# Moving the output-gate product of an mLSTM stage from GpSimd to VectorE, and loading its two factors together

## The chip, the core and the metric

The kernel runs on one core of one Trainium2 chip. A core has a matrix engine (TensorE, in the rows PE for its matmuls and PEld for its weight loads), a vector engine (VectorE, DVE), a scalar engine (ScalarE, ACT), a general engine (GpSimd, POOL) and a queue engine (SyncE, SP) that here only issues transfers (DMAs) between the off-chip memory and the on-chip buffers. Each engine carries out its own list of instructions in the order in which the program gave it, and waits at counting semaphores for the others. The metric is the device time of one execution in microseconds (us), the median of several runs.

## The reference

One encoder layer is computed for two sequences, of 1024 and 512 tokens, with a model width of 1024. A normalised input is projected to many columns; from them come two branches, an mLSTM with 4 heads of width 256 in both directions and a grouped attention with 16 heads. The part that matters here is the end of the mLSTM branch:

```python
qm, km, vm = to_heads(q_m), to_heads(k_m) * (DH_M ** -0.5), to_heads(v_m)
h_f = _mlstm_dir(qm, km, vm, ig[0], lf[0])
h_b = flip(_mlstm_dir(flip(qm), flip(km), flip(vm), flip(ig[1]), flip(lf[1])))
h_mem = (h_f + h_b).transpose(0, 2, 1, 3).reshape(B, S, W_M)
y_m = (h_mem * jax.nn.sigmoid(o_m.astype(f32)) * jax.nn.silu(z_m.astype(f32))).astype(x.dtype) @ w_mo
```

The memory output `h_mem` is multiplied by two gates, sigmoid(o) and silu(z), before the projection `w_mo`. The gates are 1536 x 1024 numbers each, in float32.

## The kernel before

The program has six stages with a barrier between them: `project` (the input projection, until about 1330 us of the span), `prepare_gates`, `mlstm` (about 1350 to 1646 us), `rotate`, `attend` and `finish`. Only `mlstm` is touched. Every large product is made of three matmuls of split operands: a "high" part that ScalarE makes by a copy, and a "low" part, the remainder, that VectorE makes by a subtraction.

`mlstm` works through 12 units. A unit u is one head and one chunk of 512 tokens (the chunks of a head in the order 2, 0, 1), and has four blocks of 128 tokens. A block n takes these steps: VectorE makes the arguments of the decay (L907), ScalarE its exponentials (L824 to L831), TensorE the scores (`scores`, into m_scr), VectorE the weighted scores (L918, L922), ScalarE their high part (L838) and VectorE their low part (L929). Four blocks later TensorE makes the output (`out`, into m_both), for chunks 0 and 1 with a contribution from the other half of the sequence (into m_misc), which VectorE adds (`cross add`, L950). The output of a unit's first block cannot start until the low parts of all four of its blocks are there (L1045). When a unit's output is complete VectorE makes the denominators (L961 to L966), ScalarE and VectorE combine the directions (L862, L971), and VectorE multiplies by the gates (`apply gate`, L941). TensorE then transposes the unit's result in two halves (`flip`, L1082), ScalarE copies it out (L890) and SyncE stores it.

What sets the order is a list written by `mlstm_plan`: each step gets a time in ticks, one tick for a block, and each engine's list is sorted by it. Nothing is planned at run time: an engine works through its list and waits where it has to. A unit is four ticks long, so that unit u starts at tick 4u.

The gates reach the chip like this. SyncE loads sigmoid(o) of unit u into `gate_o[u % 2]` (step `load o`, tick 4u + 5.4, L753), and silu(z) into the only buffer `gate_z` (step `load z`, tick 4u + 6.7, L761); each is 512 KB. The load of o waits until TensorE has made both flips of unit u - 2, which read the same buffer (L752); their second half stands at tick 4u + 4.85 of TensorE's list. The load of z waits for the gate product of unit u - 1, which reads `gate_z` (L760). GpSimd multiplies the two in place (L787 to L790) and raises `oz_made`, for which `apply gate` waits (L939) at tick 4u + 10.5. GpSimd has nothing else to do in this stage, but for some constants at its start.

The pieces of q, k and v for the next head are loaded by SyncE from the same list (`load piece`, L739), each as soon as one of three buffers is free (L731).

Of the kernel before, what the change touches and what calls it, by code (L numbers as in the profile page):

```python
# [16 lines left out]
CH = 512  # L17
# [6 lines left out]
CREDIT = 1  # L24
# [543 lines left out]
BLK = CH // P  # L568
CHUNK_ORDER = (2, 0, 1)
NUNIT = HM * NCH  # L570
# [5 lines left out]
LAG = BLK  # L576
# [6 lines left out]
def unit_of(u):  # L583
    return u // NCH, CHUNK_ORDER[u % NCH]
# [7 lines left out]
def mlstm_plan():  # L592

    plan = {e: [] for e in ("sp", "pool", "act", "dve", "pe")}

    def at(engine, tick, kind, *n):
        plan[engine].append((tick, len(plan[engine]), kind, n))

    head = BLK * NCH
    for h in range(HM):  # L600
        for m in range(NPIECE):
            tick = h * head + PIECE_AT[m]
            at("sp", tick - 3.2, "load piece", h * NPIECE + m)
            at("act", tick, "piece high", h * NPIECE + m)
            at("dve", tick + 0.3, "piece low", h * NPIECE + m)
        for c, start in ((1, 3.9), (0, 7.9)):
            for half in range(2):
                tick = h * head + start + half
                at("pe", tick, "turn", h, c, half)
                at("act", tick + 0.3, "turned high", h, c, half)  # L610
                at("dve", tick + 0.45, "turned low", h, c, half)
                at("pe", tick + 2, "state", h, c, half)
                at("act", tick + 2.35, "state high", h, c, half)
                at("dve", tick + 2.5, "state low", h, c, half)
    for u in range(NUNIT):
        at("sp", BLK * u - 3.5, "load max", u)
        at("sp", BLK * u + 5.4, "load o", u)
        at("sp", BLK * u + 6.7, "load z", u)
        done = BLK * u + BLK + LAG
        at("dve", done + 0.25, "denominator", u)  # L620
        for j in range(BLK):
            at("act", done + 0.3 + 0.5 * j, "first", u, j)
            at("dve", done + 0.5 + 0.5 * j, "second", u, j)
        at("dve", done + 2.5, "apply gate", u)
        for half in range(2):
            at("pe", done + 3.85 + half, "flip", u, half)
            at("act", done + 4.25 + half, "flip out", u, half)
        at("sp", done + 6.0, "store", u)
    for n in range(NTICK):
        cross = crossing(unit_of(n // BLK)[1]) is not None  # L630
        at("dve", n - 0.9, "argument", n)
        at("act", n - 0.6, "decay", n)
        at("pe", n, "scores", n)
        at("dve", n + 0.35, "weigh", n)
        at("act", n + 0.6, "weight high", n)
        at("dve", n + 0.8, "weight low", n)
        at("pe", n + LAG + 0.1, "out", n)
        if cross:
            at("act", n + LAG + 0.5, "cross", n)
            at("dve", n + LAG + 0.95, "cross add", n)  # L640
        at("act", n + LAG + 0.97, "take", n)
    for steps in plan.values():
        steps.sort()
    return plan


def mlstm(nc, p_feat, p_tok, neg_max, columns, g_mem):

    with Scope(nc, "m") as sc:
# [18 lines left out]
        gate_o = [sc.sb(f"gate_o{b}", [P, BLK, DM]) for b in range(2)]  # L668
        gate_z = sc.sb("gate_z", [P, BLK, DM])
# [9 lines left out]
        o_loaded, z_loaded = sc.sems("o_loaded", 2), sc.sem("z_loaded")  # L679
# [9 lines left out]
        oz_made, gated, flipped, flat_made = (sc.sem(n) for n in ("oz_made", "gated", "flipped", "flat_made"))  # L689
# [30 lines left out]
        with nc.Block() as block:  # L720

            @block.sync
            def _(sp):
                sp.dma_start(cols[:].rearrange("p n h d t -> p (n h d t)"), columns[:, :]).then_inc(cols_loaded, 16)
                for _, _, kind, n in plan["sp"]:
                    if kind == "load piece":
                        m = n[0]
                        h, (name, c) = m // NPIECE, PIECES[m % NPIECE]
                        t = slice(c * CH, (c + 1) * CH)
# [10 lines left out]
                    elif kind == "load max":  # L740
                        u = n[0]
                        h, c = unit_of(u)
                        if u >= 2:
                            sp.wait_ge(dec_made, CREDIT + BLK * (u - 1))
                        sp.dma_start(nmax[u % 2][:], neg_max[h:h + 1, :, c * CH:(c + 1) * CH].to_broadcast([P, NDIR, CH]))\
                            .then_inc(max_loaded[u % 2], 16)
                    elif kind == "load o":
                        u = n[0]
                        h, c = unit_of(u)
                        t = slice(c * CH, (c + 1) * CH)  # L750
                        if u >= 2:
                            sp.wait_ge(flipped, CREDIT + 2 * (u - 1))  # L752
                        sp.dma_start(gate_o[u % 2][:], p_tok[t, S_OM + h * DM:S_OM + (h + 1) * DM]  # L753
                                     .rearrange("(b p) c -> p b c", p=P)).then_inc(o_loaded[u % 2], 16)
                    elif kind == "load z":
                        u = n[0]
                        h, c = unit_of(u)
                        t = slice(c * CH, (c + 1) * CH)
                        if u:
                            sp.wait_ge(oz_made, CREDIT + u)  # L760
                        sp.dma_start(gate_z[:], p_tok[t, S_ZM + h * DM:S_ZM + (h + 1) * DM]  # L761
                                     .rearrange("(b p) c -> p b c", p=P)).then_inc(z_loaded, 16)
                    elif kind == "store":
                        u = n[0]
                        h, c = unit_of(u)
                        sp.wait_ge(flat_made, CREDIT + 2 * (u + 1))
                        sp.dma_start(g_mem[h * DM:(h + 1) * DM, c * CH:(c + 1) * CH].rearrange("(b p) t -> p b t", p=P),
                                     flat[u % 2][:]).then_inc(stored[u % 2], 16)
# [4 lines left out]
            def _(pool):  # L773
# [10 lines left out]
                make_identity(nc, pool, ident, ident_made)  # L784
                pool.wait_ge(ident_made, CREDIT + 2)
                nc.gpsimd.tensor_copy(ident_r[:], ident[:]).then_inc(ident_made, 1)
                for u in range(NUNIT):  # L787
                    pool.wait_ge(o_loaded[u % 2], CREDIT + 16 * (u // 2 + 1))
                    pool.wait_ge(z_loaded, CREDIT + 16 * (u + 1))
                    nc.gpsimd.tensor_mul(gate_o[u % 2][:], gate_o[u % 2][:], gate_z[:]).then_inc(oz_made, 1)  # L790

            @block.scalar
            def _(act):
# [100 lines left out]
            def _(dve):  # L894
                dve.wait_ge(cols_loaded, CREDIT + 16)
                dve.wait_ge(mask_made, CREDIT + 3)
                for _, _, kind, n in plan["dve"]:
                    if kind == "argument":
                        n = n[0]
                        u, j = n // BLK, n % BLK  # L900
                        h, c = unit_of(u)
# [9 lines left out]
                    elif kind == "weigh":  # L911
                        n = n[0]
# [12 lines left out]
                    elif kind == "weight low":  # L925
                        n = n[0]
                        u, j = n // BLK, n % BLK
# [3 lines left out]
                    elif kind == "piece low":  # L931
                        m = n[0]
                        name, cut, src = piece_cut(m)
                        c = PIECES[m % NPIECE][1]
                        dve.wait_ge(piece_hi, CREDIT + m + 1)
                        nc.vector.tensor_sub(lo[name][c][cut], src, hi[name][c][cut].bitcast(F32)).then_inc(piece_lo, 1)
                    elif kind == "apply gate":
                        u = n[0]
                        dve.wait_ge(oz_made, CREDIT + u + 1)  # L939
# [2 lines left out]
                    elif kind == "cross add":  # L942
                        n = n[0]
                        u, j = n // BLK, n % BLK
# [7 lines left out]
                    elif kind == "denominator":  # L952
                        u = n[0]
# [1069 lines left out]
```

## Time and profile before

| | |
|---|---|
| median of 3 runs | 2692.25 us (2691.4 to 2694.65) |
| the profiled execution | 2692.25 us, with a span of 2690.5 us between first and last instruction |
| mean granted clock of TensorE | 0.958 of full |
| TensorE busy over the span | 2434.4 us (90%) |
| VectorE busy | 1139.7 us (42%) |
| ScalarE busy | 919.1 us (34%) |
| GpSimd busy | 838.5 us (31%) |

The profile is that of one execution. Its span is 1.75 us shorter than the time of the same execution. The shares over the whole span say little of one stage: the `mlstm` stage is 296 us long, 11% of the span, and has a row of its own below. Times in the rows count from the start of the span.

### The profile page before, as it was taken

How to read it: one execution, taken by the hardware profiler on the slowest of the kernel's cores; microseconds unless marked ns; L12 is line 12 of the kernel's file. 1: busy time of each engine (PE TensorE's matmuls, PEld its weight loads, DVE VectorE, ACT ScalarE, POOL GpSimd, SP SyncE). 2: the span in 40 equal slices, each digit the busy share in tenths (PEclk: the TensorE clock that was granted, in tenths of full speed). 3: DMA queues.
4: the chain of work that ended last, by engine and by line, in shares of the span. 5: the costliest groups of instructions: out<-in, count | busy, mean ns of one | idle time of the engine just before them, and what ended most of it. 6: DMA issues, size and time to landing. Idle time of an engine off the chain costs nothing. (4 is left out here: it accounts for less than half of the span.)

```text
span 2690.5 us, 32130 instructions
## 1 busy us (share of the span) xinstructions
PE 2434.4 (90%) x11864; PEld 2024.3 (75%) x11864; DVE 1139.7 (42%) x1787; ACT 919.1 (34%) x1694; POOL 838.5 (31%) x575
## 2 busy tenths in 40 slices
PE   6999999999999999999478884896899898959998
PEld 5888888888888888888368884775777777748887
DVE  6111111111111111110368883895788888852232
ACT  5111111111111111111357663342788787752121
POOL 4211111111111111110001112553677676756320
PEclk9999999999999999999779996998999999989999
DMA  4322222222222222211055545587432222126332
GB/s 164 110 86 87 78 78 78 78 78 78 78 78 79 87 85 79 78 55 48 20 166 165 159 134 190 190 288 227 146 103 85 83 85 84 32 75 203 119 129 89
DMA packets 179263, 293.01 MB, mean 109 GB/s; under 512 B 7064, under 2 KB 77464, under 8 KB 179136
## 3 DMA queue, kind: packets, MB, share of 16 engines
q1 hardware_dynamic: 142576, 218.90, 24.9%
q10 hardware_dynamic: 36560, 72.45, 7.4%
q8 instruction: 76, 1.25, 0.2%
q14 instruction: 51, 0.42, 0.0%
HBM read 184.07 MB, written 107.25 MB: 108 GB/s over the span
## 5 line engine op out<-in xcount | busy, mean ns | idle before, releaser
L136 DVE CAST a_w_hi<-a_raw 128x512 fp32r<-128x512 f32 (+1 forms) x152 | 170.8, 1194 | 995.1 <-PE a_acc L153 995.1
L142 POOL TENSOR_TENSOR a_w_lo<-a_raw,a_w_hi 128x512 fp32r<-128x512 f32 (+1 forms) x160 | 219.6, 1406 | 982.2 <-DVE a_w_hi L136 982.2
L190 ACT ACTIVATE a_stage<-a_acc 128x512 f32<-128x512 f32 x228 | 136.2, 598 | 1081.0 <-PE a_acc L153 1081.0
L151 PE MATMUL a_acc<-a_act_hi,a_w_hi 128*128 128x512 f32 x984 | 383.4, 390 | 0.0
L152 PE MATMUL a_acc<-a_act_lo,a_w_hi 128*128 128x512 f32 x984 | 383.0, 389 | 0.0
L153 PE MATMUL a_acc<-a_act_hi,a_w_lo 128*128 128x512 f32 x984 | 382.9, 389 | 0.0
L1594 POOL TENSOR_TENSOR t_prob<-t_prob,t_rsum 128x1024 f32<-128x1024 f32 (+1 forms) x192 | 308.3, 1609 | 126.2 <-DVE t_rsum L1614 126.2
L151 PE MATMUL a_acc<-a_w_hi,a_act_hi 128*128 128x512 f32 x864 | 336.1, 389 | 0.0
L152 PE MATMUL a_acc<-a_w_lo,a_act_hi 128*128 128x512 f32 x864 | 336.1, 389 | 0.0
L153 PE MATMUL a_acc<-a_w_hi,a_act_lo 128*128 128x512 f32 x864 | 336.1, 389 | 0.0
L1610 DVE TENSOR_REDUCE t_nmax<-t_scr 128x1 f32<-128x1024 f32 (+1 forms) x192 | 199.2, 1037 | 42.2 <-PE t_scr L1673 42.0
L1673 PE MATMUL t_scr<-t_k,t_q 128*128 128x512 f32 x640 | 187.1, 408 | 32.6 <-DMA t_k<-stacks 24.0
L153 PEld LDWEIGHTS a_acc<-a_act_hi,a_w_lo 128*128 128x128 f32 x984 | 184.8, 188 | 38.5
L151 PEld LDWEIGHTS a_acc<-a_act_hi,a_w_hi 128*128 128x128 f32 x984 | 184.9, 188 | 38.3
L152 PEld LDWEIGHTS a_acc<-a_act_lo,a_w_hi 128*128 128x128 f32 x984 | 184.8, 188 | 38.2
L1620 DVE TENSOR_TENSOR t_pt_lo<-t_flip,t_pt_hi 128x512 fp32r<-128x512 f32 x320 | 206.8, 679 | 8.8 <-ACT t_pt_hi L1651 7.5
L1682 PE MATMUL t_flip<-t_ident,t_prob 128*128 128x128 f32 x1280 | 184.2, 277 | 25.3 <-DVE t_pt_lo L1620 24.9
L1641 ACT ACTIVATE t_prob<-t_scr,t_nmax 128x1024 f32<-128x1024 f32 (+1 forms) x192 | 187.5, 976 | 45.5 <-DVE t_nmax L1610 33.0
L1682 PEld LDWEIGHTS t_flip<-t_ident,t_prob 128*128 128x128 f32 x1280 | 150.6, 142 | 66.8 <-DVE t_pt_lo L1620 32.1
L152 PEld LDWEIGHTS a_acc<-a_w_lo,a_act_hi 128*128 128x128 f32 x864 | 162.2, 188 | 33.7
L151 PEld LDWEIGHTS a_acc<-a_w_hi,a_act_hi 128*128 128x128 f32 x864 | 162.2, 188 | 33.7
L153 PEld LDWEIGHTS a_acc<-a_w_hi,a_act_lo 128*128 128x128 f32 x864 | 162.2, 188 | 33.7
(208 smaller groups left out, 4083.4 us busy)
## 6 DMA issues: line engine op xcount, KB each, us to landing
a_raw<-w_in SPq DMA_DIRECT2D x19, 2048.0 KB, 7.7
p_feat<-a_stage ACTq DMA_DIRECT2D x30, 1024.0 KB, 4.2
p_tok<-a_stage ACTq DMA_DIRECT2D x27, 1024.0 KB, 4.2
stacks<-r_flat SPq DMA_DIRECT2D x12, 1536.0 KB, 7.5
m_raw<-p_feat SPq DMA_DIRECT2D x24, 512.0 KB, 4.3
t_q<-stacks SPq DMA_DIRECT2D x8, 1536.0 KB, 6.3
t_k<-stacks SPq DMA_DIRECT2D x16, 768.0 KB, 8.3
r_x<-p_tok SPq DMA_DIRECT2D x12, 768.0 KB, 4.8
```

The source lines that it names most:

```text
L136: nc.vector.tensor_copy(g.w_hi[:, slot, k, 0:width], g.raw[:, k, 0:width]).then_inc(g.hi_split[slot], 1)
L142: nc.gpsimd.tensor_sub(g.w_lo[:, slot, k, 0:width], g.raw[:, k, 0:width], g.w_hi[:, slot, k, 0:width].bitcast(F32)).then_inc(g.lo_split[sl ...
L151: nc.tensor.matmul(out, stat_hi(k), mov_hi(k), start=(k == 0), stop=False)
L152: nc.tensor.matmul(out, stat_hi(k), mov_lo(k), start=False, stop=False)
L153: last = nc.tensor.matmul(out, stat_lo(k), mov_hi(k), start=False, stop=(k == KT - 1))
L190: nc.scalar.activation(g.stage[:, q, j, :], g.acc[n % NB][:], func).then_inc(g.evacuated[n % NB], 1)
L1594: nc.gpsimd.tensor_mul(prob[n % 3][:, 0:w], prob[n % 3][:, 0:w], rsum[:, 1, n % 4:n % 4 + 1].to_broadcast([P, w])).then_inc(normed, 1)
L1610: nc.vector.tensor_reduce(out=nmax[:, n % 4:n % 4 + 1], in_=scr[n % 2][:, 0:w], axis=AX.X, op=ALU.max, negate=True).then_inc(max_made, 1)
L1620: nc.vector.tensor_sub(pt_lo[b][place(m, i)], flip[x % FLIPS][:], pt_hi[b][place(m, i)].bitcast(F32)).then_inc(lo_made[x % FLIPS], 1)
L1641: nc.scalar.activation(prob[n % 3][:, 0:w], scr[n % 2][:, 0:w], ACT.Exp, bias=nmax[:, n % 4:n % 4 + 1], accum_out=rsum[:, 0, n % 4:n % 4 + ...
L1673: ins = nc.tensor.matmul(scr[n % 2][:, i * CH:(i + 1) * CH], q_t[s][:, hd % 2, q * P:(q + 1) * P], k_t[s][:, part, keys], start=(part == 0 ...
L1682: ins = nc.tensor.transpose(flip[x % FLIPS][:, j, :], prob[n % 3][:, (4 * i + j) * P:(4 * i + j + 1) * P], ident[:])
```

## The change

Three things are changed in the plan and in the code that carries it out.

1. The two loads `load o` and `load z` become one step, `load gates`, at tick 4u + 1.5 of SyncE's list. It first waits for the flips of unit u - 2 and issues the load of o, then waits for the gate product of unit u - 1 and issues the load of z. Both waits are the ones that were there.
2. The gate product leaves GpSimd, whose loop over the units goes.
3. VectorE gets it as a new step `gate` at tick 4u + LAG + 0.5, which is 4u + 4.5. It waits for both loads.

```diff
--- before.py
+++ after.py
@@ mlstm_plan
         at("sp", BLK * u - 3.5, "load max", u)
-        at("sp", BLK * u + 5.4, "load o", u)
-        at("sp", BLK * u + 6.7, "load z", u)
+        at("sp", BLK * u + 1.5, "load gates", u)
         done = BLK * u + BLK + LAG
+        at("dve", BLK * u + LAG + 0.5, "gate", u)
         at("dve", done + 0.25, "denominator", u)
@@ mlstm, SyncE
-                    elif kind == "load o":
+                    elif kind == "load gates":
                         u = n[0]
                         h, c = unit_of(u)
                         t = slice(c * CH, (c + 1) * CH)
...
                             sp.wait_ge(flipped, CREDIT + 2 * (u - 1))
                         sp.dma_start(gate_o[u % 2][:], p_tok[t, S_OM + h * DM:S_OM + (h + 1) * DM]
                                      .rearrange("(b p) c -> p b c", p=P)).then_inc(o_loaded[u % 2], 16)
-                    elif kind == "load z":
-                        u = n[0]
-                        h, c = unit_of(u)
-                        t = slice(c * CH, (c + 1) * CH)
                         if u:
                             sp.wait_ge(oz_made, CREDIT + u)
                         sp.dma_start(gate_z[:], p_tok[t, S_ZM + h * DM:S_ZM + (h + 1) * DM]
@@ mlstm, GpSimd
-                for u in range(NUNIT):
-                    pool.wait_ge(o_loaded[u % 2], CREDIT + 16 * (u // 2 + 1))
-                    pool.wait_ge(z_loaded, CREDIT + 16 * (u + 1))
-                    nc.gpsimd.tensor_mul(gate_o[u % 2][:], gate_o[u % 2][:], gate_z[:]).then_inc(oz_made, 1)
@@ mlstm, VectorE
+                    elif kind == "gate":
+                        u = n[0]
+                        dve.wait_ge(o_loaded[u % 2], CREDIT + 16 * (u // 2 + 1))
+                        dve.wait_ge(z_loaded, CREDIT + 16 * (u + 1))
+                        nc.vector.tensor_mul(gate_o[u % 2][:], gate_o[u % 2][:], gate_z[:]).then_inc(oz_made, 1)
```

VectorE's list around the gate product of unit 3, before (m_wgt are the weighted scores of block 16, m_num the combination of the directions of unit 2, m_v_lo a low part of the next head's v):

```order
L918 SCALAR_TENSOR_TENSOR m_wgt<-m_scr,m_dec 128x512
L922 SCALAR_TENSOR_TENSOR m_wgt<-m_scr,m_dec 128x128
L971 SCALAR_TENSOR_TENSOR m_num<-m_num,m_inv 128x256
L936 TENSOR_TENSOR m_v_lo<-m_raw,m_v_hi 128x4x256
L929 TENSOR_TENSOR m_w_lo<-m_wgt,m_w_hi 128x640
L971 SCALAR_TENSOR_TENSOR m_num<-m_num,m_inv 128x256
L907 SCALAR_TENSOR_TENSOR m_arg<-m_nmax,m_cols,m_mask 128x128 x2
```

And in the changed program (its lines are numbered some 3 to 8 lower; L933 is the new step):

```order
L910 SCALAR_TENSOR_TENSOR m_wgt<-m_scr,m_dec 128x512
L914 SCALAR_TENSOR_TENSOR m_wgt<-m_scr,m_dec 128x128
L968 SCALAR_TENSOR_TENSOR m_num<-m_num,m_inv 128x256
L933 TENSOR_TENSOR m_gate_o<-m_gate_o,m_gate_z 128x1024
L928 TENSOR_TENSOR m_v_lo<-m_raw,m_v_hi 128x4x256
L921 TENSOR_TENSOR m_w_lo<-m_wgt,m_w_hi 128x640
L968 SCALAR_TENSOR_TENSOR m_num<-m_num,m_inv 128x256
L899 SCALAR_TENSOR_TENSOR m_arg<-m_nmax,m_cols,m_mask 128x128 x2
```

One instruction is put in; everything behind it on VectorE now comes after the two loads of unit 3. The other units have the same place, behind the weighted scores of block 4u + 4.

SyncE's list over the gate loads of units 2 and 3, before (m_raw are pieces of q, k and v, m_nmax the running maxima, g_mem<-m_flat the store of a finished unit):

```order
L739 DMA m_raw<-p_tok 128x4x256
L753 DMA m_gate_o<-p_tok 128x4x256
L767 DMA g_mem<-m_flat 128x2x512
L739 DMA m_raw<-p_tok 128x4x256
L761 DMA m_gate_z<-p_tok 128x4x256
L739 DMA m_raw<-p_feat 128x2x512
L745 DMA m_nmax<-neg_max 128x2x512
L753 DMA m_gate_o<-p_tok 128x4x256
L739 DMA m_raw<-p_feat 128x2x512
L767 DMA g_mem<-m_flat 128x2x512
L761 DMA m_gate_z<-p_tok 128x4x256
```

And in the changed program:

```order
L739 DMA m_raw<-p_feat 128x2x512
L753 DMA m_gate_o<-p_tok 128x4x256
L757 DMA m_gate_z<-p_tok 128x4x256
L739 DMA m_raw<-p_feat 128x2x512 x2
L745 DMA m_nmax<-neg_max 128x2x512
L739 DMA m_raw<-p_tok 128x4x256
L753 DMA m_gate_o<-p_tok 128x4x256
L757 DMA m_gate_z<-p_tok 128x4x256
L763 DMA g_mem<-m_flat 128x2x512
L739 DMA m_raw<-p_tok 128x4x256
L739 DMA m_raw<-p_feat 128x2x512
```

The load of z now stands right behind that of o, and the pair stands one to three pieces and one store earlier.

## Rows read from the trace of the kernel before

**Rows 1.** Windows, the mlstm stage: start:end, length, busy us, TensorE's clock, DMA share, GB/s.

```profile
1350.00:1646.00 296.00, 247.78 (x1616) 224.98 (x1616) 234.92 (x452) 194.28 (x404) 38.13 (x27) 0.90 0.48 150
```

**Rows 2.** Waits in the stage: waiter, waited-for: us in total, times, longest.

```profile
POOL m_gate_o L790 <- DMA m_gate_z<-p_tok: 244.3, 12, 34.5
...
DVE m_w_lo L929 <- ACT m_w_hi L838: 18.5, 26, 1.3
...
DVE m_wgt L918 <- PE m_scr L998: 9.2, 9, 1.4
```

**Rows 3.** Timeline around unit 3: start us, length us, engine, line, operation.

```profile
1445.22 0.48 DVE L971 SCALAR_TENSOR_TENSOR m_num<-m_num,m_inv 128x256 f32<-128x256 f32 x1
...
1446.87 0.60 PE L1082 MATMUL m_misc<-m_ident,m_gate_o 128*128 128x128 f32 x4
...
1447.50 0.36 SPq L753 DMA_DIRECT2D m_gate_o<-p_tok  x1
...
1455.98 5.33 POOL L790 TENSOR_TENSOR m_gate_o<-m_gate_o,m_gate_z 128x1024 f32<-128x1024 f32 x1 [17.52 <-DMA m_gate_z<-p_tok]
```

**Rows 4.** Timeline at unit 2: VectorE at the new step's place, TensorE's flip of unit 0.

```profile
1421.07 0.60 PE L1082 MATMUL m_misc<-m_ident,m_gate_o 128*128 128x128 f32 x4
...
1421.21 0.48 DVE L971 SCALAR_TENSOR_TENSOR m_num<-m_num,m_inv 128x256 f32<-128x256 f32 x1
```

**Rows 5.** The gate loads by line: first that of o, then that of z.

```profile
L753 SPq DMA_DIRECT2D m_gate_o<-p_tok x12: 359/469/507, 1376.4 to 1624.1; - x12
...
DMA to landing us min/median/max: 3.5/5.4/5.9
```

```profile
L761 SPq DMA_DIRECT2D m_gate_z<-p_tok x12: 468/470/1347, 1382.1 to 1625.1; - x12
...
DMA to landing us min/median/max: 4.4/5.5/6.9
```

**Rows 6.** Timeline of VectorE: an operation alone, and stretched while GpSimd multiplies.

```profile
1410.54 1.22 DVE L941 TENSOR_TENSOR m_gate_o<-m_gate_o,m_num 128x1024 f32<-128x1024 f32 x1
...
1458.98 2.73 DVE L907 SCALAR_TENSOR_TENSOR m_arg<-m_nmax,m_cols,m_mask 128x128 f32<-128x128 f32 x2
...
1464.06 0.61 DVE L907 SCALAR_TENSOR_TENSOR m_arg<-m_nmax,m_cols,m_mask 128x128 f32<-128x128 f32 x2
...
1593.25 2.30 DVE L941 TENSOR_TENSOR m_gate_o<-m_gate_o,m_num 128x1024 f32<-128x1024 f32 x1
```

**Rows 7.** Windows, units 2 to 10: new step's place to the unit's last m_w_lo.

```profile
1421.77:1441.29 19.52, 13.99 (x92) 12.50 (x91) 15.75 (x27) 12.89 (x27) 2.41 (x1) 0.95 0.61 188
...
sum 169.87, PE 148.65 PEld 136.78 DVE 144.63 ACT 114.86 POOL 28.07; mean PE 16.52 PEld 15.20 DVE 16.07 ACT 12.76 POOL 3.12
```

**Rows 8.** Windows, a unit's first output matmul to the end of its flip.

```profile
1444.18:1447.47 3.29, 3.29 (x22) 3.29 (x21) 3.05 (x5) 2.70 (x7) 0.00 (x0) 0.70 0.02 5
1466.26:1468.66 2.40, 2.40 (x23) 2.40 (x22) 1.73 (x5) 2.30 (x7) 0.00 (x0) 1.00 0.03 7
...
sum 26.45, PE 26.45 PEld 26.44 DVE 22.25 ACT 19.74 POOL 0.00; mean PE 2.64 PEld 2.64 DVE 2.22 ACT 1.97 POOL 0.00
```

**Rows 9.** Windows, TensorE idle, slow and fast again.

```profile
1436.00:1440.00 4.00, 0.26 (x1) 0.26 (x2) 3.67 (x6) 1.08 (x3) 2.41 (x1) 0.92 0.61 199
1440.00:1446.00 6.00, 6.00 (x23) 5.42 (x24) 4.54 (x13) 4.97 (x12) 0.00 (x0) 0.50 0.12 45
1446.00:1452.00 6.00, 6.00 (x46) 5.74 (x46) 4.55 (x10) 4.73 (x12) 0.00 (x0) 0.99 0.57 184
```

**Rows 10.** Timeline of the stage's end.

```profile
1623.43 0.60 PE L1082 MATMUL m_misc<-m_ident,m_gate_o 128*128 128x128 f32 x4
1623.68 0.43 DVE L950 TENSOR_TENSOR m_num<-m_both,m_xe 128x257 f32<-128x257 f32 x1 [0.67 <-PE m_both L998]
...
1627.10 0.28 PE L996 MATMUL m_both<-m_v_hi,m_w_hi 128*128 128x258 f32 x1
...
1632.19 1.33 DVE L961 SCALAR_TENSOR_TENSOR m_inv<-m_num,m_cols 128x8 f32<-128x8 f32 x1
```

## The prediction

> **What bounds the kernel now.** I read the windows of the stages first, then the waits of the mlstm stage, then the timeline of its units, and last the landing times of its transfers. The change lies in one stage, 296 us long. In it TensorE is busy for 247.8 us and VectorE for 234.9 us [rows 1]: neither has much room, and the reader should see two engines that take turns in holding each other up. GpSimd is the idle one: it waits 244.3 us in all for its twelve z transfers, and nobody is listed as waiting for its product [rows 2]. So the product is not late today. VectorE's longest kind of wait is short and frequent, for ScalarE's high part, 18.5 us in 26 pieces; it waits 9.2 us for the scores [rows 2].
>
> A unit takes 22.5 us. I measure that from the end of the flip at 1421.67 us (unit 0's second half, rows 4) to the end of the flip at 1624.03 us (unit 9's, rows 10): 202.4 us over nine units.
>
> **What the new place waits for.** VectorE reaches the new step's place for unit 3 at 1445.70 us, when the L971 in front of it ends. The load of o for that unit must wait for the flip of unit 1, which ends at 1447.47; SyncE issues it at 1447.50, so that wait binds it already today [rows 3]. At unit 2 the flip ends at 1421.67 and VectorE is at the place at 1421.69 [rows 4]. The same two points lie 0 to 1.9 us apart in all units from 2 to 10. Putting `load gates` four ticks earlier in SyncE's list therefore brings nothing for o: the flip it waits for does not come earlier. It does bring z forward, to 0.45 us behind o. But VectorE stands in front of the step before its data have even been asked for, and must wait for a whole transfer. The landing takes 3.5 to 5.9 us (median 5.4) for o and 4.4 to 6.9 us (median 5.5) for z [rows 5]. From the flip's end to the data I take 0.03 + 0.45 + 5.5, and 0.2 for two 512 KB transfers that now share the engines: 6.2 us; bounds 4.9 and 7.0.
>
> **What is queued behind it, and who waits for that.** On VectorE: the low part of block 4u + 4's weights, the cross adds, the arguments of the decay, the low parts of pieces. TensorE can run ahead meanwhile, through the scores of blocks 4u + 5 and 4u + 6 and the output of block 4u + 1; then it needs the cross add of block 4u (where the unit has one) or the weighted scores of block 4u + 5. That is about a tick and a third of its work, and it hides the wait for TensorE at that moment. It does not help in the end, since the places form a closed chain from unit to unit: flip of unit u - 2, the two transfers, the gate step of unit u, VectorE's list down to the low part of block 4u + 7, TensorE's first output of unit u + 1, the flip of unit u - 1, and so on. Each link is in list order or behind a semaphore. The length of the chain is a floor under the time of a unit. Its links, for the nine steps from unit 2 to unit 11:
>
> - Transfers: 9 x 6.2 = 55.8 us (44 to 63).
> - The product on VectorE: an operation of the same kind and shape, L941, takes 1.22 us alone [rows 6]. 9 x 1.22 = 11.0 us.
> - VectorE from the place to the last low part: the nine windows sum to 169.9 us, in which it is busy for 144.6 us, and so waits for 25.3 us [rows 7]. Out of the busy time goes the stretching by GpSimd. L907's pair takes 0.61 us alone and 2.73 us beside the GpSimd product; the least stretched of the nine, an L941, takes 2.30 instead of 1.22 us [rows 6]. By the rows the nine stretches are 1.1 to 2.2 us, together 17.3 us. This leaves 127.3 us of work. Of the waits those for the scores go, as TensorE is ahead now, and those for the high part stay; I keep two thirds, 16.9 us. Together 144 us (127 with no wait left, 153 with all of them).
> - TensorE from the first output to the flip's end: 2.40 us at full clock, 3.29 us where the granted clock was 0.70; ten windows sum to 26.5 us [rows 8]. In the new chain TensorE arrives early and idles before that point. After 4 us of near idleness it ran 6 us at 0.50, its 1.2 GHz level, and then at 0.99 again [rows 9]. So I take 3.0 us: 9 x 3.0 = 27 us (21.6 at full clock, 31 at 3.4 each).
>
> Sum: 55.8 + 11.0 + 144 + 27 = 237.8 us, against 202.4 us now: +35.4 us, or 26.4 us a unit. Since the sum is longer than what TensorE or VectorE needs by itself (TensorE's 22.5 us today has idle time in it), the chain sets the pace.
>
> **The two ends.** Units 0 and 1 have no flip to wait for, and their data are there. There VectorE wins a stretch and pays the product: about 2 x (2.15 - 1.22) = 1.9 us won. At the end, the gate step of unit 11 ends 6.2 + 1.22 us after the flip of unit 9, so at 1631.45 on the old scale. The cross add that stands behind it started at 1623.68 and its output's successor on TensorE at 1627.10 [rows 10]; that one now starts at about 1631.9, 4.8 us later. The last stretch, L961's 1.33 us [rows 10], falls away. I put +4 us.
>
> Total: 35.4 + 4 - 1.9 = +37.5 us. The profiled execution took 2692.25 us, its span 2690.5 us, and it is itself the median of the runs; so I forecast 2692.25 + 37.5 = 2729.8, rounded to 2730 us.
>
> **What else moves.** SyncE's list is held at `load gates` until the flip, 3.35 ticks past its planned time. Behind it stand up to two pieces, a store and the maxima of a later unit. The store is not urgent. The pieces come some 1 us after the flip and land at about the same time as z or a microsecond later; ScalarE then waits at its `piece high` step, but VectorE is waiting in the same interval. I cost this at nothing on the strength of that cover; without it, a microsecond per unit, 9 us. The stages after mlstm begin behind a barrier and are only shifted.
>
> **Rivals.**
>
> 1. *The stretch is what mattered* (faster). The trace shows VectorE's instruction lasting as long as GpSimd's product, some 2.1 us longer than alone [rows 6]. Taking that away twelve times and adding twelve products gives 12 x (1.22 - 2.15) = -11 us: 2681 us. It holds if the data are there when VectorE arrives, which needs the flip 6 us ahead of the place; the rows have it 0 to 1.9 us behind [rows 3, 4]. The Trainium skill, page "SBUF — State Buffer", section "Who interferes with whom", says that a VectorE instruction with two SBUF inputs contends with a GpSimd instruction that reads SBUF, over a port pair that one of them holds alone. The stretched rows agree, and by that rule alone the move would be a gain.
> 2. *TensorE's lead hides the wait* (no change). If the waits on ScalarE vanish, the flip tail stays at full clock and the transfers take 4.9 us, the chain is 44 + 11 + 127 + 21.6 = 204 us, as long as now; with the ends, +4 us. It needs three lower bounds at once.
> 3. *The late pieces and the slow clock add up* (slower still). With upper bounds, 63 + 11 + 153 + 31 = 258 us, that is +56 us, and with 9 us for the pieces and 2 us for the ends +67 us: 2759 us. It decides from the point at which ScalarE's `piece high` of a new head lands later than z does. Half of this, 2745 us, lies inside the range.
> 4. *The move does nothing*: if VectorE were always further behind than the transfers, the gate step would find its data there. That would need VectorE 6 us later at each unit than now, which only a slowdown elsewhere can make; it is a part of rival 2.
>
> **How the numbers follow.** Forecast 0.77, rival 1 0.04, rivals 2 and 4 together 0.05, rival 3 0.14. A measurement of this kernel tells about 0.2%, 5.4 us, from no change. Rival 1 is faster; rivals 2 and 4, but for a fifth of them that ends above that, are within 0.2%; all else is slower: 0.04, 0.04, 0.92. The range goes from +16 us (a wait of 5.3 us, half of VectorE's waits gone, flips at full clock: 47.7 + 11 + 140 + 21.6 = 220, +18, less 2) to +60 us: 2708 to 2752.
>
> **What would show it.** A wait of VectorE's new line for m_gate_z, ten times, 5.5 to 8.5 us each and 60 to 75 us in all. GpSimd at nothing in the stage, and L907 and L941 back at their short times, so that VectorE's busy time there falls by about 10 us in spite of the new step. The stage at 333 us instead of 296, TensorE's granted clock in it lower than 0.90, and flips of units 0 and 9 some 238 us apart. The load of o issued within 0.1 us of the flip's end in all units from 2 on. Wrong would be: waits of the new line under 3 us, or a stage that grows while TensorE waits for something other than VectorE.

## The result and the profile after

| | before | after |
|---|---|---|
| median (4 runs each, side by side) | 2691.82 us | 2755.57 us |
| lowest to highest | 2686.81 to 2694.65 | 2754.99 to 2756.97 |
| ratio, 95% interval | | 1.024 [1.0222, 1.0257] |
| span of the profiled execution | 2690.5 us | 2751.6 us |
| the mlstm stage | 296 us | 360 us |
| TensorE's granted clock in it | 0.90 | 0.84 |

The change costs 63.7 us. The forecast was 2730 us with a range of 2708 to 2752. The sign was right, the size was not: the time lies 3.6 us above the range, and the rise is 1.7 times the forecast one.

The stage as one window of the changed kernel (start:end, length, busy us of TensorE, its weight loads, VectorE, ScalarE and GpSimd, granted clock, DMA share, GB/s):

```profile
1350.00:1710.00 360.00, 262.65 (x1616) 239.38 (x1616) 226.22 (x464) 196.72 (x404) 1.91 (x15) 0.84 0.37 124
```

Against [rows 1] the stage does the same 1616 matmuls and 12 more VectorE instructions, but VectorE is busy for 8.7 us less. TensorE's busy time rose by 14.9 us at its slower clock; the other 49 of the 64 us are idle time on it. The groups of VectorE in the stage that changed most (busy us, mean ns of one, idle time ahead of them and its cause), first the kernel before, then the changed one:

```profile
L907 DVE SCALAR_TENSOR_TENSOR m_arg<-m_nmax,m_cols,m_mask 128x128 f32<-128x128 f32 x96 | 41.1, 469 | 0.5 <-DMA m_nmax<-neg_max 0.5
L941 DVE TENSOR_TENSOR m_gate_o<-m_gate_o,m_num 128x1024 f32<-128x1024 f32 x12 | 17.7, 1474 | 0.2
```

```profile
L899 DVE SCALAR_TENSOR_TENSOR m_arg<-m_nmax,m_cols,m_mask 128x128 f32<-128x128 f32 x96 | 29.1, 344 | 0.4 <-DMA m_nmax<-neg_max 0.4
L933 DVE TENSOR_TENSOR m_gate_o<-m_gate_o,m_gate_z 128x1024 f32<-128x1024 f32 x12 | 14.7, 1224 | 72.6 <-DMA m_gate_z<-p_tok 72.6
L938 DVE TENSOR_TENSOR m_gate_o<-m_gate_o,m_num 128x1024 f32<-128x1024 f32 x12 | 14.6, 1216 | 0.2
```

The arguments of the decay took 469 ns each before and the application of the gate 1474 ns; they take 344 and 1216 now. So the stretch by GpSimd is gone, and twelve products of 1.22 us have come in its place. Without these products VectorE is busy for 226.22 - 14.7 = 211.5 us in the stage, against 234.92 us before: all twelve stretches together were 23.4 us. But ahead of the products stands a wait of 72.6 us. The waits of the stage (waiter, waited-for, us in total, times, longest):

```profile
DVE m_gate_o L933 <- DMA m_gate_z<-p_tok: 72.6, 10, 7.7
ACT m_dec L823 <- DVE m_arg L899: 69.6, 22, 7.4
...
ACT m_k_hi L804 <- DMA m_raw<-p_feat: 30.2, 3, 13.9
PE m_misc L993 <- DVE m_kt_lo L977: 25.9, 5, 6.8
...
PE m_misc L993 <- ACT m_flat L882: 16.4, 2, 8.2
```

ScalarE and TensorE now wait for what stands behind the product in VectorE's list (m_arg, m_kt_lo). Of the 30.2 us of the key pieces, 13.9 are the first piece of the stage, which was waited for before too; the other two are new.

### The loop, link by link

I laid windows that touch, each starting where the one before ends, along the chain that the prediction added up, from the end of the flip of unit 0 (1422.25) to that of unit 9 (1683.15). Each sum below is the last row of such a list of nine windows. The first list goes from a flip's end to the start of the product:

```profile
1422.25:1427.50 5.25, 5.25 (x35) 4.74 (x35) 0.00 (x1) 2.90 (x8) 0.00 (x0) 1.00 0.78 256
...
sum 51.34, PE 39.08 PEld 33.72 DVE 0.01 ACT 18.98 POOL 0.00; mean PE 4.34 PEld 3.75 DVE 0.00 ACT 2.11 POOL 0.00
```

The second goes from the product's end to the end of the unit's last low part:

```profile
1428.73:1445.14 16.41, 9.85 (x53) 8.83 (x54) 13.89 (x27) 8.45 (x17) 0.00 (x0) 0.82 0.23 81
...
sum 153.43, PE 110.81 PEld 104.08 DVE 127.14 ACT 85.03 POOL 0.00; mean PE 12.31 PEld 11.56 DVE 14.13 ACT 9.45 POOL 0.00
```

The third goes from there to TensorE's first output matmul of the unit:

```profile
1445.14:1448.02 2.88, 2.88 (x8) 2.30 (x9) 2.13 (x9) 2.43 (x5) 0.00 (x0) 0.50 0.00 0
...
1474.34:1477.08 2.74, 2.74 (x18) 2.15 (x17) 2.31 (x9) 2.21 (x6) 0.00 (x0) 1.00 0.01 3
...
sum 21.22, PE 21.22 PEld 17.28 DVE 17.42 ACT 16.34 POOL 0.00; mean PE 2.36 PEld 1.92 DVE 1.94 ACT 1.82 POOL 0.00
```

And the fourth, the one of [rows 8], to the end of the flip:

```profile
sum 23.91, PE 23.91 PEld 23.90 DVE 8.39 ACT 21.48 POOL 0.00; mean PE 2.66 PEld 2.66 DVE 0.93 ACT 2.39 POOL 0.00
```

| link, nine times | forecast | measured | error |
|---|---|---|---|
| transfers | 55.8 | 51.3 | -4.5 |
| product | 11.0 | 11.0 | 0 |
| VectorE to the last low part | 144 | 153.4 | +9.4 |
| last low part to first output | not in the sum | 21.2 | +21.2 |
| first output to the flip's end | 27 | 23.9 | -3.1 |
| sum | 237.8 | 260.9 | +23.1 |

The reader should see in the third list that TensorE is busy in all of its 21.22 us. When the low part is ready, TensorE is still at the transposes and the scores that stand ahead of the output in its list. This link was there before the change, and the same nine windows of the kernel before show it:

```profile
1441.29:1444.18 2.89, 2.89 (x9) 2.31 (x10) 2.14 (x9) 2.43 (x5) 0.00 (x0) 0.50 0.00 0
...
sum 17.24, PE 17.12 PEld 13.79 DVE 13.65 ACT 14.97 POOL 0.00; mean PE 1.90 PEld 1.53 DVE 1.52 ACT 1.66 POOL 0.00
```

It could be seen ahead of the run: the window of [rows 7] ends at 1441.29 and the first of [rows 8] starts at 1444.18.

The two ends of the stage I read from the first transfer of the stage (L724) to the first one behind the next barrier, before and after:

```profile
1350.67 0.35 SPq L724 DMA_DIRECT2D m_cols<-columns  x1
...
1648.72 0.34 SPq L1194 DMA_DIRECT2D r_gain<-q_gain  x1
```

```profile
1352.17 0.36 SPq L724 DMA_DIRECT2D m_cols<-columns  x1
...
1713.58 0.34 SPq L1191 DMA_DIRECT2D r_gain<-q_gain  x1
```

By this measure the stage takes 298.05 us before and 361.41 us after, 63.4 us more. The nine units of the loop give 260.9 - 202.4 = 58.5 us of it, the part ahead of the flip of unit 0 gives -0.9 us, and the part behind the flip of unit 9 gives +5.7 us. Outside the stage the changed kernel's profiled execution is 1.5 us longer ahead of it and 3.8 us shorter behind it. The change touches nothing there, and the time of the kernel before varies by up to 8 us from run to run.

### The profile page after: what moved, and what is told of

It reads as the page before. It is cut to its first block and busy times, and to the rows that moved or that the text cites. A ratio compares the mean times of both kernels' runs of the same rounds, so it can differ in the third digit from the quotient of the medians.

```text
span 2751.6 us, 32130 instructions
## 1 busy us (share of the span) xinstructions
PE 2447.2 (89%) x11864; PEld 2036.8 (74%) x11864; DVE 1131.1 (41%) x1799; ACT 922.1 (34%) x1694; POOL 802.4 (29%) x563
## 5 line engine op out<-in xcount | busy, mean ns | idle before, releaser
L1670 PE MATMUL t_scr<-t_k,t_q 128*128 128x512 f32 x640 | 183.6, 401 | 33.2 <-DMA t_k<-stacks 23.9
```

The lines of the kernel that those rows point to most:

```text
L1670: ins = nc.tensor.matmul(scr[n % 2][:, i * CH:(i + 1) * CH], q_t[s][:, hd % 2, q * P:(q + 1) * P], k_t[s][:, part, keys], start=(part == 0 ...
```

## The experiments

Loop A is the one above: flip of unit u - 2, the two loads, the product on VectorE, the list behind it, the output, the flip of unit u - 1. Loop B is a second suspect: the flip, SyncE's held list, the pieces issued behind it, ScalarE's copies of them, VectorE's low parts, the output, the next flip. The experiments were measured in three groups, each beside its own runs of the kernel before, whose medians were 2690.82, 2691.18 and 2691.47 us. Each ratio is against the median of its own group.

### Is it the place of the product?

**late_gate**, the changed kernel with the product two ticks later:

```diff
-        at("dve", BLK * u + LAG + 0.5, "gate", u)
+        at("dve", BLK * u + LAG + 2.5, "gate", u)
```

> The changed kernel with the gate step of VectorE two ticks later (4u + 6.5 instead of 4u + 4.5), SyncE's list as in the change. Chain theory (flip, transfer, gate step and VectorE's list form a closed loop): VectorE arrives some 11 us after the flip, the data are there, the wait of 72.6 us goes; 2680 to 2692 us, the lower end if the stretching by GpSimd (26 us in all against 14.6 us for twelve products) was worth something. Theory of SyncE's list (the pieces and stores held up behind the early load step cost the time): its list is unchanged, so 2735 us or more. Theory of VectorE's load (the product is too much for a bound engine): about 2692 + 15 = 2707 us.

Measured: 2733.53 us, ratio 1.0161 [1.0144, 1.0178]. The product's wait went as expected, to 1.0 us in all, and yet most of the loss stayed. What waits is another row (waits, ScalarE):

```profile
ACT m_k_hi L804 <- DMA m_raw<-p_feat: 42.4, 6, 13.7
```

That is loop B: with VectorE no longer standing at the product, the late pieces hold ScalarE. Loop A is not the whole cause.

**three_buffers**, the changed kernel with three buffers for o, so that the load waits for the flip of unit u - 3:

```diff
-        gate_o = [sc.sb(f"gate_o{b}", [P, BLK, DM]) for b in range(2)]
+        gate_o = [sc.sb(f"gate_o{b}", [P, BLK, DM]) for b in range(3)]
...
-                        if u >= 2:
-                            sp.wait_ge(flipped, CREDIT + 2 * (u - 1))
+                        if u >= 3:
+                            sp.wait_ge(flipped, CREDIT + 2 * (u - 2))
...
-                        dve.wait_ge(o_loaded[u % 2], CREDIT + 16 * (u // 2 + 1))
+                        dve.wait_ge(o_loaded[u % 3], CREDIT + 16 * (u // 3 + 1))
```

> The changed kernel with three buffers for o instead of two, so that the load of unit u waits for the flips of unit u - 3, four ticks earlier; the gate step stays at 4u + 4.5. Chain theory: the flip is over before SyncE gets to the load step at 4u + 1.5, the transfer is 3 ticks (16 us) ahead of VectorE, no wait; 2680 to 2692 us. Theory of VectorE's load: about 2707 us. The theory of SyncE's list foresees a gain as well here, since the list is no longer held; this run does not separate it from the chain.

Measured: 2671.04 us, ratio 0.9929 [0.9913, 0.9946]: 85 us under the changed kernel and 20 us under the kernel before. The waits list neither the product nor a piece beyond the stage's start (13.7 us). Both loops start at the flip, and with a third buffer neither binds.

### Which part of the change does it?

**merged_loads_gpsimd**, the kernel before with SyncE's part of the change alone; the product stays on GpSimd:

```diff
-        at("sp", BLK * u + 5.4, "load o", u)
-        at("sp", BLK * u + 6.7, "load z", u)
+        at("sp", BLK * u + 1.5, "load gates", u)
```

> Only the SyncE part of the change: both loads in one step at 4u + 1.5, the product on GpSimd as before. Chain theory: nothing in VectorE's list waits for the loads but the last multiplication at 4u + 10.5, so the time is that of before within 0.3%, 2684 to 2700 us. Theory of SyncE's list: most of the 64 us shows, 2735 us or more. In between, say 2705, would be the price of pieces that land late for ScalarE.

Measured: 2729.81 us, ratio 1.0149 [1.0132, 1.0166]. SyncE's part alone costs 39 us. That is far from no change and 5 us short of what was expected if SyncE's list were most of the loss. Two rows of its waits, and its timeline around unit 3 (start us, length us, engine, line, operation):

```profile
ACT m_k_hi L807 <- DMA m_raw<-p_feat: 44.1, 6, 14.0
...
1448.50 0.36 SPq L752 DMA_DIRECT2D m_gate_o<-p_tok  x1
...
1450.00 0.47 SPq L738 DMA_DIRECT2D m_raw<-p_tok  x1
...
1457.76 1.06 ACT L807 ACTIVATE m_v_hi<-m_raw 128x1024 fp32r<-128x1024 f32 x1 [5.70 <-DMA m_raw<-p_tok]
1458.86 1.23 DVE L931 TENSOR_TENSOR m_v_lo<-m_raw,m_v_hi 128x1024 fp32r<-128x1024 f32 x1 [6.58 <-ACT m_v_hi L807]
```

The value piece is issued 1.5 us behind the load of o, which was held for the flip. ScalarE can take it at 1457.76, and VectorE, which needs ScalarE's copy, goes on at 1458.86 after a wait of 6.58 us. Of the 44.1 us 14.0 are the first piece of the stage, as before; the other five waits for key pieces and three for value pieces (15.6 us) make 45.7 us, enough for the 39. That the hold for the flip is the cause, and not the new order of the list, is shown by three_buffers_gpsimd below: it has the same order without the hold, and takes 2692.0 us. Loop B was not laid out link by link as loop A was.

**loads_after_pieces**, the changed kernel with the loads behind the unit's pieces, and so without loop B:

```diff
-        at("sp", BLK * u + 1.5, "load gates", u)
+        at("sp", BLK * u + 4.2, "load gates", u)
```

> The changed kernel with its load step at 4u + 4.2 of SyncE's list instead of 4u + 1.5, so that the pieces, maxima and stores planned between the two are issued first and the list is held for 0.65 ticks instead of 3.35; the gate step of VectorE stays at 4u + 4.5. This isolates the loop flip, gate transfer, gate step. Theory of two loops (that one, and a second one flip, pieces, ScalarE's copies, VectorE): the gate loop is as long as before, only the units in which ScalarE waited 8 us for a piece get shorter by 2 to 4 us; 2738 to 2752 us. Theory that the held list is the main cause and the gate wait a small addition (2756 less the 39 us that the merged loads cost alone): 2710 to 2722 us.

Measured: 2752.88 us, ratio 1.023 [1.0213, 1.0247], just above the range expected for two loops. ScalarE waits for no piece beyond the stage's start, and VectorE waits at the product as in the changed kernel:

```profile
DVE m_gate_o L933 <- DMA m_gate_z<-p_tok: 69.1, 11, 7.2
```

Against the kernel before, loop A alone costs 62 us, loop B alone 39 (with the product on GpSimd), and both together 64. They do not add: they run side by side from the same flip to the same VectorE. That is why one must look at each with the other one taken away.

**late_after_pieces**, both moves, loads at 4.2 and product at LAG + 2.5:

> The same place of the load step, 4u + 4.2, and the gate step of VectorE at 4u + 6.5: neither loop is left. Both theories: below the kernel before, 2670 to 2690 us; 2671 if what the three buffers brought came from the product's place, near 2690 if it came from the earlier transfers. If it stays above 2700 a third cause is open.

Measured: 2675.23 us, ratio 0.9937 [0.9921, 0.9954]. With two buffers, and both loops out of the way, the product on VectorE is a gain:

```profile
DVE m_gate_o L933 <- DMA m_gate_z<-p_tok: 1.3, 1, 1.3
```

Four runs with the product on VectorE now differ in two places alone, and so compare like with like:

| | loads at 4u + 1.5 (loop B) | loads at 4u + 4.2 |
|---|---|---|
| product at 4u + 4.5 (loop A) | 2755.57 us | 2752.88 us |
| product at 4u + 6.5 | 2733.53 us | 2675.23 us |

Against the kernel with neither loop, A costs 78 us, B 58 and both 80: nearly the longer of the two, and not their sum of 136. The 62 and 39 us above are smaller, since in them a loop is set against the kernel before, which has the stretch by GpSimd in its time.

**half_tick_rule**, the loads at 4.2 and the product halfway, at LAG + 1.5:

> The load step at 4u + 4.2 as in the run with the loads behind the pieces, and the gate step at 4u + 5.5, one tick (5.5 us) later than in the change and one earlier than in the run that was fastest with two buffers. The gate data come 5.2 to 5.7 us after the flip, and VectorE came to 4u + 4.5 at 0.6 to 1.5 us before the flip's end there. Loop theory: VectorE now arrives about 4 to 5 us after the flip, waits 0.5 to 2 us, and the loop is no longer than a unit; 2675 to 2688 us. If the cost fell in proportion to the distance instead (2753 at 4.5, 2675 at 6.5), it would be about 2714 us.

Measured: 2683.09 us, ratio 0.9971 [0.9959, 0.9983]. Product places 4.5, 5.5 and 6.5 give 2752.9, 2683.1 and 2675.2 us. Nine tenths of the gain come with the first tick. At 5.5 nine of the ten waits are 0.8 to 1.5 us and one is 4.7:

```profile
DVE m_gate_o L933 <- DMA m_gate_z<-p_tok: 15.7, 10, 4.7
```

### Is the loop's length what counts?

If the loop sets the pace, each link made shorter must come back at about its full length.

**z_ahead**, the changed kernel with the load of z as a step of its own ahead of that of o:

```diff
+        at("sp", BLK * u + 1.2, "load z", u)
```

> The changed kernel with the load of z as a step of its own at 4u + 1.2, ahead of the load of o; z waits only for the product of unit u - 1, so it lands long before. Only o is left behind the flip. o landed 3.6 us after its issue in the changed kernel, z 5.3 us after an issue 0.4 us later. Chain theory: the link shrinks from 5.7 to about 3.6 us, the ten waits from 72.6 to about 52 us, and each microsecond counts once per unit: 2756 - 9 x 2.1 = 2737 us. Theory of SyncE's list: the list is held until the same flip, so no change, 2752 to 2758 us.

Measured: 2734.64 us, ratio 1.0165 [1.0148, 1.0182], 21 us under the changed kernel. Only one transfer is left behind the flip, and the product's wait is now for it:

```profile
DVE m_gate_o L938 <- DMA m_gate_o<-p_tok: 54.4, 10, 5.8
```

The wait shrank by 18.2 us and the time by 21.

**flip_ahead_of_output**, the changed kernel with the second half of the flip 0.8 tick earlier, ahead of an output in TensorE's list:

```diff
-            at("pe", done + 3.85 + half, "flip", u, half)
-            at("act", done + 4.25 + half, "flip out", u, half)
+            at("pe", done + 3.85 + 0.2 * half, "flip", u, half)
+            at("act", done + 4.25 + 0.2 * half, "flip out", u, half)
```

> The changed kernel with the second half of each flip on TensorE moved from 4u + 4.85 to 4u + 4.05 of its list, ahead of the first output of the unit (and ScalarE's copy with it). Both loops begin with the end of this flip. The move takes out of them the output (1.8 of the 2.4 to 3.2 us from first output to flip), and the wait for the last low part. Loop theory: at least 9 x 1.8 = 16 us less, with the wait for the low part up to 40 us; 2716 to 2740 us. If the time of a unit were set by the work of the engines and not by the loop: no change, 2753 to 2758 us.

Measured: 2730.27 us, ratio 1.0148 [1.0133, 1.0164], 25 us less: more than the missing link's 21.2 us and less than the last two links together (45.1).

**cross_copy_ahead_of_decay**, the changed kernel with ScalarE's copy for the cross add ahead of the decay:

```diff
-            at("act", n + LAG + 0.5, "cross", n)
+            at("act", n + LAG + 0.35, "cross", n)
```

> The changed kernel with ScalarE's copy of the cross term (m_xe) at n + LAG + 0.35 instead of + 0.5 of its list, so that it stands ahead of the decay of block n + 5, which waits for VectorE's arguments. In the changed kernel TensorE waits 3.40 us for that copy in units 2, 5 and 8, ahead of the transposes and scores that precede the next unit's first output. Theory that this stretch of TensorE's list is a link of the loop that was left out of the forecast: 2 to 3.4 us less in each of three units, 2745 to 2750 us. If it lies beside the loop: 2753 to 2758 us.

In the changed kernel TensorE waits 3.40 us for that copy, m_xe, in units 2, 5 and 8, so that its transposes and scores come late and delay the output. Unit 2:

```profile
1443.58 0.48 PE L1061 MATMUL m_misc<-m_ident_r,m_k_hi 128*128 128x128 f32 x1 [3.40 <-ACT m_xe L839]
1444.32 0.82 DVE L921 TENSOR_TENSOR m_w_lo<-m_wgt,m_w_hi 128x640 fp32r<-128x640 f32 x1 [0.80 <-ACT m_w_hi L830]
1445.35 0.73 PE L993 MATMUL m_scr<-m_q_hi,m_k_hi 128*128 128x512 f32 x1
...
1448.02 0.42 PE L993 MATMUL m_both<-m_v_hi,m_w_hi 128*128 128x258 f32 x1
```

Measured: 2744.62 us, ratio 1.0199 [1.0183, 1.0215], 11 us less. In units 2, 5 and 8 the missing link fell from 2.88 to 0.05 us, together 8.5 us; TensorE stands ready and waits for the low part itself:

```profile
1444.35 0.39 PE L993 MATMUL m_both<-m_v_hi,m_w_hi 128*128 128x258 f32 x1 [1.61 <-DVE m_w_lo L921]
```

So the missing link was on the path. Its remaining part, in the other units, was not taken away by itself.

**three_buffers_cross**, the same move in three_buffers, where no loop binds (5 rounds):

> Three buffers for o with the product on VectorE, the fastest complete kernel so far at 2671 us, and the same move of ScalarE's copy of the cross term. There TensorE waits 2.6 us for m_xe in three units. If these waits lie on the path: 2661 to 2667 us; if TensorE's or VectorE's work bounds the units: 2669 to 2673 us.

Measured: 2674.22 us, ratio 0.9934 [0.992, 0.9948]: no gain over three_buffers, 0.9929 [0.9913, 0.9946]. The time lies even 1.2 us above the range expected for no gain. A wait for the same copy (3.4 us on the loop, 2.6 us in three_buffers) is worth 11 us on the loop, and no gain is seen beside it.

### What is the stretch worth?

**before_no_product**, the kernel before without the multiplication of o with silu(z); its loads stay, and those that waited for the product's semaphore now wait for the semaphores of the loads:

```diff
-                    nc.gpsimd.tensor_mul(gate_o[u % 2][:], gate_o[u % 2][:], gate_z[:]).then_inc(oz_made, 1)
...
-                        dve.wait_ge(oz_made, CREDIT + u + 1)
+                        dve.wait_ge(o_loaded[u % 2], CREDIT + 16 * (u // 2 + 1))
```

> The kernel before without the product with silu(z): GpSimd's loop is left out, silu(z) is loaded but not applied, the last multiplication takes sigmoid(o) alone. It measures what GpSimd's product costs through the stretching of VectorE's instructions (17 us over nine units, some 23 us over twelve). Theory that VectorE is as much a bound as TensorE: 2668 to 2682 us. Theory that TensorE hides it: 2688 to 2693 us.

Measured: 2668.34 us, ratio 0.9916 [0.99, 0.9933], so 23 us. One row of its VectorE groups:

```profile
L903 DVE SCALAR_TENSOR_TENSOR m_arg<-m_nmax,m_cols,m_mask 128x128 f32<-128x128 f32 x96 | 29.2, 345 | 0.5 <-DMA m_nmax<-neg_max 0.5
```

The arguments are back at 345 ns as in the changed kernel. The nine stretches that the prediction adds up make 17.3 us, or 23 for twelve, and the busy time of the stage gives 23.4. The time that came back is as large, as if every stretch had been on the path. Since the run takes away the whole product and not the stretch alone, 23 us is what both are worth.

**three_buffers_gpsimd**, three buffers and the merged loads, but the product on GpSimd:

> Three buffers for o and the merged load step at 4u + 1.5, with the product on GpSimd as before. Next to the three buffers with the product on VectorE (2671 us) it separates the two sources of that gain. If the stretching by GpSimd is the source: 2682 to 2694 us. If SyncE's list, which is never held now, is the source: 2668 to 2678 us.

Measured: 2692.0 us, ratio 1.0000 [0.999, 1.0009]. So the 20 us of three_buffers are not from earlier loads, but from the product's leaving GpSimd. As the Trainium skill has it, page "SBUF — State Buffer", section "Who interferes with whom", a VectorE instruction with two SBUF inputs contends with a GpSimd instruction that reads SBUF, for ports that only one of them can hold. The pair of runs agrees: 2692.0 with the product on GpSimd and 2671.0 on VectorE, though VectorE has twelve instructions more. How the ports are held within an instruction no run here shows.

## Why the prediction was right and wrong

**Right.**

- The mechanism. VectorE stands at the product ten times, 6.8 to 7.7 us each, 72.6 us in all (forecast 5.5 to 8.5 and 60 to 75). The load of o is issued 0.03 us after the flip, z 0.4 us later.
- Undoing the closed chain undoes the loss, if loop B goes with it (late_after_pieces, three_buffers). What is taken out of the chain comes back: one transfer 21 us (z_ahead), three times 2.83 us of TensorE's list 11 us (cross_copy_ahead_of_decay).
- VectorE's busy time in the stage fell by 8.7 us (about 10 forecast), its work in the second link is 127.1 us (127.3), the product's 11.0 us is exact, and the granted clock is below 0.90. The ends of the stage gave -0.9 and +5.7 us where -1.9 and +4 were forecast.

**Wrong: the sum was not closed.** The chain as written goes from "the low part of block 4u + 7" to "TensorE's first output", as if one followed the other at once. Between them stood 17.2 us of TensorE's list before the change and 21.2 us after it, of which the sum held nothing. This is the step that failed, and the largest error: 21.2 of the 23.1 us by which the loop was longer than its sum. In units 2, 5 and 8 that link ran at a clock of 0.50, after TensorE had idled, before the change [rows 9] and after it.

**Wrong: VectorE's waits were cut to two thirds.** I kept 16.9 of 25.3 us because TensorE would be ahead. All stayed: 153.4 - 127.1 = 26.3 us. The waits for the scores, which were to go, even rose in the stage, from 9.2 us [rows 2] to 15.1:

```profile
L910 DVE SCALAR_TENSOR_TENSOR m_wgt<-m_scr,m_dec 128x512 f32<-128x512 f32 x48 | 32.8, 684 | 15.1 <-PE m_scr L995 15.1
```

TensorE is not ahead for long. The timeline of unit 3:

```profile
1450.50 0.60 PE L1079 MATMUL m_misc<-m_ident,m_gate_o 128*128 128x128 f32 x4
1451.13 0.36 SPq L753 DMA_DIRECT2D m_gate_o<-p_tok  x1
1451.53 0.51 SPq L757 DMA_DIRECT2D m_gate_z<-p_tok  x1
...
1452.63 0.47 SPq L739 DMA_DIRECT2D m_raw<-p_tok  x1
1454.91 0.28 PE L995 MATMUL m_both<-m_v_hi,m_w_lo 128*128 128x258 f32 x1
...
1457.11 1.23 DVE L933 TENSOR_TENSOR m_gate_o<-m_gate_o,m_gate_z 128x1024 f32<-128x1024 f32 x1 [7.57 <-DMA m_gate_z<-p_tok]
...
1462.01 0.55 PE L993 MATMUL m_misc<-m_v_hi,m_kt_hi 128*128 128x258 f32 x1 [6.82 <-DVE m_kt_lo L977]
```

TensorE stops 4.1 us after the flip, at the state update, and waits 6.82 us for m_kt_lo, which stands behind the product on VectorE. The "tick and a third" of lead was counted without the state update. In units 3, 6 and 9 TensorE then restarts with VectorE and not ahead of it, and VectorE's waits for it stay. That these waits stay for this reason in every unit was not tried by itself.

**Right by cover, and mis-sized as a danger: the pieces.** I put SyncE's held list at nothing under cover of the product's wait, and at 9 us without it. The cover holds for the most part: loads_after_pieces, which takes the pieces out, saved 2.7 us by the medians, which is not clear of the spread of its runs (2746.60 to 2754.47). Its profiled execution is the fastest of the four, and there the stage is 7.8 us shorter than in the changed kernel (353.6 against 361.4). The cover is thin in two units (4 and 7), where the key piece lands last and TensorE waits for what stands behind it on ScalarE:

```profile
1487.61 1.06 ACT L804 ACTIVATE m_k_hi<-m_raw 128x1024 fp32r<-128x1024 f32 x1 [8.15 <-DMA m_raw<-p_feat]
...
1489.94 0.58 PE L993 MATMUL m_misc<-m_st_hi,m_q_hi 128*128 128x258 f32 x1 [8.17 <-ACT m_flat L882]
```

But the price without cover was far off: 39 us in merged_loads_gpsimd, not 9. I had priced the pieces' lateness behind z, about 1 us a unit; without the product's wait it is their lateness behind the flip, a whole transfer, that counts, and it closes a loop of its own.

**Sizes that erred the other way.** The transfers took 51.3 us instead of 55.8. Of two loads issued 0.4 us apart the first landed in a median of 3.6 us and the second in 5.3, where I took 5.5 and 0.2 for sharing. The medians of [rows 5] mixed loads that led with loads that followed another (see the last section). First output to flip took 23.9 instead of 27 us.

**The rivals.** Rival 1's price for the stretch, -11 us, was too small: -20 us (three_buffers) and -16 us (late_after_pieces) were measured with the product on VectorE and its data there. The stretch was sized nearly right, 12 x 2.15 = 26 us; the prediction's own nine stretches (17.3 us) make 23 for twelve, as the busy time does. The product was not: 12 x 1.22 = 14.6 us were added in full, while three_buffers with all twelve products on VectorE is only 2.7 us above before_no_product without any. Perhaps most of the product fits where VectorE idles; this was not tried. Rival 3 (2759 us) came nearest in size, with another cause: it added slow flips and late pieces, while the flips ran fast and the pieces stayed mostly under cover. Its 258 us for the loop, against a measured 260.9, match by chance. The 2745 us that it calls half of its rise is the middle between 2730 and 2759 us, and the upper end of the range, +60 us, has no sum of its own; with all upper bounds and nothing for the pieces the sum was +58.

## What to carry to other kernels

When a step is moved to a place where it must wait for something that a later engine releases, add the whole loop with windows that touch, end to start, so that no stretch of any engine's list is left between two links. Look also at what stands behind a wait in a list that issues transfers: it starts a second loop, and its price must be worked out with the first one gone. The cure was cheap here, one tick of place (2753 to 2683 us) or a third buffer (2671 us), and both versions then beat the kernel before, since the product no longer stretches VectorE's work.

## What of the hardware was not expected

- The landing time of a 512 KB load depended on whether it led or followed. Of two issued 0.4 us apart in the changed kernel, the first landed 3.6 us after its issue and the second 5.3 us (medians). The kernel before shows the same for the load of o alone: it took 5.4 us where it was issued 0.4 us behind a piece (units 2, 4 and 8), and 3.5 us where it led (units 6 and 10). Unit 4, then unit 6:

```profile
1471.03 0.37 SPq L739 DMA_DIRECT2D m_raw<-p_feat  x1
1471.44 0.47 SPq L753 DMA_DIRECT2D m_gate_o<-p_tok  x1
m_gate_o<-p_tok SPq DMA_DIRECT2D x1, 512.0 KB, 5.4
...
1515.65 0.36 SPq L753 DMA_DIRECT2D m_gate_o<-p_tok  x1
1516.05 0.51 SPq L739 DMA_DIRECT2D m_raw<-p_feat  x1
m_gate_o<-p_tok SPq DMA_DIRECT2D x1, 512.0 KB, 3.5
```

The last line of each three is the row of the transfers for that load alone: its size and its time to landing. In unit 6 a piece was issued 0.4 us behind the load and did not slow it.
- Moving the product off GpSimd was worth 21 us of 2692 with the same loads and buffers (three_buffers_gpsimd against three_buffers), although neither VectorE (79% busy in the stage) nor GpSimd (13%) looked like the bound by busy share [rows 1]. Each of the twelve stretches was some 2 us long.
